# Expert weights of the second turn by plain loads, third turn's gate loads ahead of the token gather

### Which function is being tuned?

```python
hid = jax.nn.silu(jnp.einsum('nd,edf->nef', x, w_gate)) * jnp.einsum('nd,edf->nef', x, w_up)
y = jnp.einsum('nef,efd->nd', hid * gates[..., None], w_down)
```

### What does the change do?

The second turn's up matrix of lane 1 and both its down matrices are loaded by the sync queue with plain DMAs into the same slots as before: the up matrix once the first turn's up product is done, the down matrices once its down product is done. They count on semaphores of their own. The first turn on GpSimd is written out as `first_turn`: after the first gate product it issues the two indirect loads of the third turn's gate matrices, then the gather of the second turn's tokens, the clearing scatter, the third turn's gather and the first turn's scatter. Before, the gather came first, then the gate loads, the clearing scatter, and the second turn's up and down loads. The second turn on GpSimd, and the later ones, keep their order; only their counts differ.

```diff
+        down_ahead_in, DOWN_AHEAD0 = cleared_d, 32
...
                 if isinstance(it, int) and it == 1:
-                    pe.wait_ge(up_ahead_in, UP_AHEAD0 + 32 * layer + 32)
-                    pe.wait_ge(e["up_in"], 16)
+                    pe.wait_ge(up_ahead_in, UP_AHEAD0 + 48 * layer + 48)
                     second_up(e["up"])
                     return
...
-                weights(W_DOWN, "down_in", it)
+                if isinstance(it, int) and it == 0:
+                    weights(W_DOWN, "down_in", it)
+                elif isinstance(it, int) and it == 1:
+                    pe.wait_ge(down_ahead_in, DOWN_AHEAD0 + 32 * layer + 32)
+                else:
+                    pe.wait_ge(e["down_in"], 32 * it - 32)
...
             def turn(it, again, more):
-                at = 2 if not isinstance(it, int) else (1, 2)[it]
-                after = 2 if isinstance(it, int) and it == 0 else 0
-                wait_turn(pool, e["gate"], it + 1, e_route, 6 * layer + 6)
-                if isinstance(it, int) and it == 0:
-                    pool.wait_ge(e_route, 6 * layer + 6)
-                    gather(1, 1)
-                    load_of([slot[:, 2 * W_GATE + lane, :] for lane in range(LANES)], full_at[:, :, 2],
-                            W_GATE, e["gate_in"], 2)
-                    clear_last(3)
-                elif not isinstance(it, int):
-                    load(it + 1, W_GATE, e["gate_in"], it * IDX + at)
+                if not isinstance(it, int):
+                    wait_turn(pool, e["gate"], it + 1, e_route, 6 * layer + 6)
+                    load(it + 1, W_GATE, e["gate_in"], it * IDX)
...
+            def first_turn():
+                third_gate = [slot[:, 2 * W_GATE + lane, :] for lane in range(LANES)]
+                pool.wait_ge(e["gate"], 1)
+                load_of(third_gate, full_at[:, :, 2], W_GATE, e["gate_in"], 1)
+                pool.wait_ge(e_route, 6 * layer + 6)
+                gather(1, 2)
+                clear_last(3)
+                pool.wait_ge(e["xp"], 2)
+                gather(2, 4)
+                pool.wait_ge(e["put"], 16)
+                pool.wait_ge(e["y_sb"], 2)
+                scatter(0, 5)
...
-            turn(0, False, True)
+            first_turn()
             turn(1, True, True)
...
+            def second(m, lane, landed):
+                at_row = ((layer * E + LANES + lane) * 3 + m) * P
+                sp.dma_start(slot[:, 2 * m + lane, :], a["w_x"][at_row:at_row + P, :]).then_inc(landed, 16)
+
+            sp.wait_ge(moe[layer]["up"], 1)
+            second(W_UP, 1, up_ahead_in)
+            sp.wait_ge(moe[layer]["y_ps"], 1)
+            for lane in range(LANES):
+                second(W_DOWN, lane, down_ahead_in)
```

More of the change, by code:

```diff
@@ L2122, in gate_up @@
                 else:
-                    pe.wait_ge(e["up_in"], 32 * it - 16)
+                    pe.wait_ge(e["up_in"], 32 * it - 32)
                 product(w_of[W_UP], W_UP, e["up"])
@@ L2263, in load_of, with indexed @@
                 ready(count)
+                indexed(dst, m, landed, only)
+            def indexed(dst, m, landed, only):
                 for lane in only:
@@ L2270, in load @@
                 rows = load_at[:, m, :, bass.ds(it, 1)].rearrange("p l n -> p (l n)")
-                only = range(LANES)
-                if m == W_UP and isinstance(it, int) and it == 1:
-                    only = range(1, LANES)
                 if m == W_UP and isinstance(it, int) and it == 2:
                     rows = full_at[:, :, 1]
-                load_of([slot[:, 2 * m + lane, :] for lane in range(LANES)], rows, m, landed, count, only)
+                load_of([slot[:, 2 * m + lane, :] for lane in range(LANES)], rows, m, landed, count)
             def clear_last(count):
@@ L2303, in turn @@
                 wait_turn(pool, e["up"], it + 1, e_route, 6 * layer + 6)
-                load(it + 1, W_UP, e["up_in"], it * IDX + after + at + 1)
+                load(it + 1, W_UP, e["up_in"], it * IDX + 1)
                 if more:
                     wait_turn(pool, e["xp"], it + 2, e_route, 6 * layer + 6)
-                    gather(it + 2, it * IDX + after + at + 2)
+                    gather(it + 2, it * IDX + 2)
                 wait_turn(pool, e["y_ps"], it + 1, e_route, 6 * layer + 6)
@@ L2309, in turn @@
                 if more:
-                    load(it + 1, W_DOWN, e["down_in"], it * IDX + after + at + 3)
+                    load(it + 1, W_DOWN, e["down_in"], it * IDX + 3)
                 wait_turn(pool, e["put"], it * 16 + 16, e_route, 6 * layer + 6)
                 wait_turn(pool, e["y_sb"], it * 2 + 2, e_route, 6 * layer + 6)
-                scatter(it, it * IDX + after + at + 2 + 2 * more)
+                scatter(it, it * IDX + 2 + 2 * more)
                 if not more:
-                    load(it + 1, W_DOWN, e["down_in"], it * IDX + after + at + 3)
+                    load(it + 1, W_DOWN, e["down_in"], it * IDX + 3)
@@ L2361, in moe_sync @@
             wait_turn(sp, e["gate"], n, e_route, 6 * layer + 3)
-            wait_turn(sp, e["down_in"], n * 32 - 32, e_route, 6 * layer + 3)
+            wait_turn(sp, e["down_in"], n * 32 - 64, e_route, 6 * layer + 3)
             wait_turn(sp, e["put"], n * 16, e_route, 6 * layer + 3)
```

### What does the profiler show before the change?

The page is one execution under the profiler, slowest core; times in us unless marked ns, Lnnn a source line. Parts: engine busy times, 40 slices in busy tenths (PEclk is TensorE's granted clock), DMA queues, the critical chain, the costliest instruction groups (busy, mean ns, idle before and its releaser), DMA issues.

```text
span 1377.2 us, 17432 instructions
## 1 busy us (share of the span) xinstructions
PE 1252.4 (91%) x6023; PEld 708.3 (51%) x6023; DVE 464.8 (34%) x1147; ACT 313.9 (23%) x659; POOL 343.2 (25%) x344
## 2 busy tenths in 40 slices
PE   3989999999999799989898989999999988989876
PEld 1447667667768566434333345666666643333223
DVE  1453564664663324301010135433334340100014
ACT  2323334324323125110010032111111510100002
POOL 0051231232221002323333310324222222334211
PEclk9889999999998899999999999999999999999998
DMA  9865435536625445899989955344336389999993
GB/s 377 342 230 211 145 147 216 198 93 225 226 57 218 152 187 212 347 392 394 405 330 426 381 230 214 96 119 146 101 118 248 152 333 392 382 423 402 426 394 138
DMA packets 92769, 351.96 MB, mean 256 GB/s; under 512 B 29157, under 2 KB 66853, under 8 KB 73792
## 3 DMA queue, kind: packets, MB, share of 16 engines
q1 hardware_dynamic: 71472, 171.86, 34.2%
q0 software_dynamic: 19008, 175.64, 31.4%
q10 hardware_dynamic: 2256, 4.02, 0.8%
HBM read 374.47 MB, written 21.60 MB: 288 GB/s over the span
## 4 chain that ended last, share of the span: by engine, by line
PE 70%; DMA 17%; DVE 5%; ACT 3%; issue 3%; POOL 2%; SPq 0%; POOLq 0%; DVEq 0%; ACTq 0%
DMA slot<-in_w_x,widx 12%; PE bank L1462 12%; PE bank L2093 9%; PE bank L2149 9%; PE bank L830 8%; PE bank L1378 6%; PE bank L925 3%; PE bank L838 3%; PE bank L367 3%; DMA slot<-in_ada_w 2%; PE bank L950 2%; PE bank L887 2%; PE bank L898 2%; PE bank L941 1%; PE bank L850 1%
## 5 line engine op out<-in xcount | busy, mean ns | idle before, releaser
L2093 PE MATMUL bank<-slot,wide 128*64 128x512 f32 x1088 | 247.9, 612 | 15.6 <-DMA slot<-in_w_x,widx 15.6
L2093 PEld LDWEIGHTS bank<-slot,wide 128*64 128x64 f32 x1088 | 84.2, 141 | 172.9 <-issue 148.2
L1462 PE MATMUL bank<-wide,slot 128*128 128x384 f32 x512 | 169.4, 487 | 0.0
L2149 PE MATMUL bank<-slot,wide 128*64 128x512 f32 x608 | 139.2, 611 | 22.2 <-DMA slot<-in_w_x,widx 14.0
L1462 PEld LDWEIGHTS bank<-wide,slot 128*128 128x128 f32 x512 | 95.6, 190 | 63.6 <-issue 1.1
L830 PE MATMUL bank<-wide,slot 128*128 128x384 f32 x384 | 126.0, 488 | 0.0
L2265 POOL DMA_INDIRECT slot<-in_w_x,widx x96 | 96.3, 1003 | 60.1 <-POOL widx L2262 41.2
L2228 DVE TENSOR_TENSOR wide<-wide,bank 128x512 f32<-128x512 f32 x19 | 13.1, 688 | 261.1 <-PE bank L2093 236.7
L830 PEld LDWEIGHTS bank<-wide,slot 128*128 128x128 f32 x384 | 72.3, 190 | 55.2 <-issue 5.9
L2149 PEld LDWEIGHTS bank<-slot,wide 128*64 128x64 f32 x608 | 47.1, 140 | 102.1 <-issue 86.2
L1378 PE MATMUL bank<-wide,slot 128*128 128x384 f32 x256 | 87.4, 502 | 6.9 <-DMA slot<-in_w_out 6.2
(11 more groups left out here) (358 smaller groups left out, 1743.8 us busy)
## 6 DMA issues: line engine op xcount, KB each, us to landing
slot<-in_ada_w SPq DMA_DIRECT2D x24, 2048.0 KB, 13.7
slot<-in_w_x SPq DMA_DIRECT2D x12, 2048.0 KB, 13.1
slot<-in_gdn_w SPq DMA_DIRECT2D x9, 2048.0 KB, 15.1
slot<-in_mlstm_w SPq DMA_DIRECT2D x16, 1024.0 KB, 6.2
wide<-rows_d SPq DMA_DIRECT2D x32, 384.0 KB, 4.4
wide<-in_w_x SPq DMA_DIRECT2D x6, 1536.0 KB, 18.8
slot<-in_w_out SPq DMA_DIRECT2D x2, 4096.0 KB, 15.2
slot<-inverse_d SPq DMA_DIRECT2D x16, 384.0 KB, 4.1
```

The lines of the kernel that those rows point to most:

```text
L1462: mm = nc.tensor.matmul(bank[:, PROJ_BANK[s], 0:T], slot[:, 0, (s * KD + k) * P:(s * KD + k + 1) * P], hnT[:, k, :], start=(k == 0), stop= ...
L2093: mm = nc.tensor.matmul(bank[lanes[lane], m, :], xgT[:, k * P + lane * CAP:k * P + (lane + 1) * CAP], w[lane][:, k, :], start=(k == 0), st ...
L2149: mm = nc.tensor.matmul(bank[lanes[lane], 5 + h, :], hidT[:, k * P + lane * CAP:k * P + (lane + 1) * CAP], w_of[W_DOWN][lane][:, k, h * 51 ...
```

### How fast was the old version?

| | |
|---|---|
| median of 3 runs | 1386.56 us (1383.26 to 1386.69) |
| profiled execution | 1379.17 us, span 1377.2 us |
| PE busy | 1252.4 us (91%) |
| POOL busy | 343.2 us (25%) |
| software queue (q0, all indirect DMAs) | 19008 packets, 175.64 MB, 31.4% of 16 engines |
| hardware queue (q1, plain loads and stores) | 71472 packets, 171.86 MB, 34.2% |
| DMA rate in the slice 550.9 to 585.3 us (first turns, layer 0) | 347 GB/s |
| DMA rate in the slice 585.3 to 619.7 us | 392 GB/s |
| DMA rate in the slice 1101.8 to 1136.2 us (first turns, layer 1) | 392 GB/s |
| first turn's gate product, layer 0 | from 554.32 us, 7.09 us long |
| DMA `slot<-in_w_x,widx` on the chain that ended last | 12% of the span |

### What happened to the run time?

The kernel now needs 1.8% more time.

| | before | after |
|---|---|---|
| median of 3 runs | 1386.56 us | 1407.65 us (1402.2 to 1410.21) |
| ratio after/before, 95% interval | | 1.0184 [1.0152, 1.0216] |
| profiled execution, span | 1379.17, 1377.2 us | 1402.2, 1400.4 us |
| software queue q0 | 175.64 MB, 31.4% | 163.06 MB, 28.6% |
| hardware queue q1 | 171.86 MB, 34.2% | 184.44 MB, 35.9% |

A forecast was written before the change was run, and what follows sets the result against it. The prediction took the matrix engine to be held by weight transfers, not arithmetic, in each mixture-of-experts stage's first two turns. It summed 20 us lost and 12 won to 8 slower, and named 1393 us, range 1379 to 1403.

The forecast's parts named there:

- 20 us lost: First two turns, both stages: gather stalls of 10 and 6 us, plus about 2 us of slow matmuls behind each.
- this mechanism: GpSimd's software queue: small transfers wait for big ones ahead, so the gather behind the gate loads lands near 577 to 582.
- The size of the stall: TensorE's wait for the late gather of the second turn's tokens: 10 us in the first stage, 6 in the second.
- 12 us won: Second turn's up and down products: about 7 us winnable in the first stage, 5 in the second, nearly all by plain loads.
- Slow matmuls behind a stall: Matmuls following the gather stall in each stage: about 2 us lost behind each stall.
- Later turns shift along unchanged: Turns after the first two of each stage: they start later but otherwise stay the same, no size given.

### Why the direction was right and the size wrong

The forecast summed 20 us lost and 12 won to 8 us slower, which from 1386.56 us is 1394.6 us; the time it named was 1393 us (0.5% slower), in a range to 1403. Measured were 1407.65 us, a ratio of 1.0184 [1.0152, 1.0216].

**The main cause is the order in the software queue.** The gather of the second turn's tokens was issued behind 4 MB of gate loads in the same queue, and TensorE stood 14.90 and 12.39 us before the first token turn, against 0.20 us and none before the change. From issue to landing the gather took 19.65 us in the first stage; before the change it took 5.2. With the gather alone put back ahead of the gate loads, and the plain loads kept, the ratio to the kernel before was 1.0025 [0.9991, 1.006] and that wait 0.18 us and none. With the order alone changed, and no plain loads, the ratio was 1.0091 [1.0068, 1.0115], and the gather took 13.5 us. The forecast had read this mechanism from the clearing scatter, which in the kernel before came as late behind the same loads; that step held. Once the gather had landed, the DMA engines stood nearly idle (share 0.02 from 583.10 to 586.50 us), for the loads that follow are issued only behind later products. The Trainium skill, in "DMA: Bandwidth & Descriptors", section "Queues, rings and completion order", has each DMA engine go round between the queues packet by packet, and, for the hardware queues of the sync engine and ScalarE, take a queue's descriptors in ring order. The waits here, 9.98 us with only the order changed, show the same order for the software queue of GpSimd.

**The size of the stall was the failed term.** The forecast took 10 us in the first stage and 6 in the second, 16 in all; measured were 27.3. It let the gather land 14 to 19 us after the first gate load's issue, after the 15.7 us that the scatter behind the same loads took to let the next one follow in the kernel before; measured were 23.7 us. (The 347 GB/s that it put down to the sync queue are the rate of all queues in that slice.) What was left out is a load that the change itself starts: the sync queue issues the second turn's up matrix (2 MB) at 568.22, 14.8 us before the gather has landed. With that load held back until the token turn was done, the waits were 9.95 and 6.27 us, the 16 of the forecast, the gather landed 17.3 us after the first gate load's issue, and the ratio 1.0102 [1.0056, 1.0149]. So some 11 us of the waits belong to that neighbour. By bytes the whole comes out alike, as an estimate: 4.19 MB of gate matrices, 0.52 of the gather and twice 2.10 of up matrices are 8.9 MB, at the 410 GB/s moved from 550 to 570 us some 22 us; the 23.7 us run from the first gate load's issue at 559.33 to the gather's landing at 583.04. With the terms as measured in the profiled executions (27.3 us of stalls and 2.7 of slow matmuls lost, 11.4 won) the forecast's sum gives 18.6 us; the first two turns took 19.1 us more, and the later turns 4.9.

**"12 us won" was right as a number and wrong as a gain of the plain loads.** The forecast credited the plain loads with ending the waits before the second turn's up and down products. These waits did end, 8.1 us and 3.3 us of slow matmuls behind them, but they ended as well in the kernel with only the order changed, which has no plain loads: while TensorE stood at the gather, the transfers caught up. And where nothing stalled at the gather, with the plain loads alone, the up product's waits ended too, yet the second token turn then waited 4.93 and 3.25 us, 8.2 in all, for its own gather, and the first two turns of both stages together took 110.01 us against 109.58. The DMA engines were 0.96 busy in that first stage (0.91 before), and that gather took 25.6 us from issue to landing where it took 13.4 with the down matrices behind it in its own queue. The forecast added up waits as if each transfer had its own bandwidth; here they shared it, and taking loads out of one queue moved the wait to the next consumer. Whether the plain loads gain something with both gathers issued ahead of all large loads was not tried. The Trainium skill, in "Trainium Kernel Development and Optimization", section "Key Constraints", says that transfers from all the issuing queues run on the same 16 DMA engines and interleave, so that issuing from several saves only issue time. The ratio of 1.0025 with the plain loads and the gather first agrees.

**Slow matmuls behind a stall** were put at 2 us a stage. They cost 1.3: the token and hidden turns took 1.97 and 1.06 us where 1.09 and 0.60 are the rule, and the down product behind them was at full rate again. As far as these runs show that was luck: with the plain up load held back, and with the order alone, the waits were shorter and yet the down product behind them also ran slow, 9.10 to 10.03 us instead of 7.09, so a stage lost 3.3 to 4.3 us.

**"Later turns shift along unchanged"** did not hold: they took 1.65 and 3.22 us more in the profiled execution. In the second stage they took 194.06, 194.12 and 194.64 us in the kernels with both the plain loads and gate loads ahead of the gather, and 190.84, 190.91 and 190.40 in the kernel before, with the order alone and with the plain loads alone. Of the 3.22 us, 1.8 are a longer busy time of TensorE (168.43 us against 166.63), the rest longer waits of TensorE. One execution of each is too little to name a cause; it stays open.

### What carries over to other kernels?

Before a large load is moved ahead of a small transfer in one queue, ask who waits for the small one: here 0.5 MB that TensorE needed next paid for 4 MB that it needed two turns later. Where the DMA engines are as busy as in these stretches (0.91 to 0.96), expect a wait removed at one consumer to come back at another, as 8.1 us did here, so sum the bytes due before each consumer rather than the waits. Count the loads that the change itself starts earlier among the neighbours.

### What was not expected of the hardware?

In the last 8 us of the 14.90 us stall the granted TensorE clock was already at its lower level (1.2 GHz, 0.50 of full), it was 0.53 in the 12 small matmuls behind it, and full again (2.4 GHz) with the down product. The kernel after, by stretch, columns as in the stage table:

```profile
575.00:583.00 8.00, 0.00 (x0) 0.00 (x0) 0.00 (x0) 0.00 (x0) 0.00 (x0) 0.50 0.87 363
583.10:586.50 3.40, 2.81 (x12) 2.40 (x12) 0.69 (x1) 1.16 (x2) 0.53 (x2) 0.53 0.02 10
586.60:593.00 6.40, 6.40 (x30) 2.21 (x32) 0.00 (x0) 0.00 (x0) 0.59 (x1) 1.00 0.25 70
```

The kernel before shows the other way round at its 4.33 us wait: full clock while TensorE stood, the lower level in the up product's first 3.8 us.

```profile
586.70:590.90 4.20, 0.00 (x0) 0.00 (x0) 0.00 (x0) 0.56 (x1) 1.21 (x2) 1.00 0.96 408
591.00:594.80 3.80, 3.80 (x10) 1.34 (x12) 0.00 (x0) 0.00 (x0) 0.00 (x0) 0.55 1.04 444
595.00:599.00 4.00, 4.00 (x21) 1.55 (x18) 0.00 (x0) 0.00 (x0) 0.00 (x0) 1.00 1.04 438
```

In these two executions a stall three times as long thus cost no more in slow matmuls than the short one: 1.3 us against some 1.7, the up product's 8.72 us (590.95 to 599.67) less the ordinary 7.0. It is no rule: with the order alone changed, the lower level held for the 12 small matmuls behind the 9.98 us stall and for the start of the down product (0.50 from 586.80 to 590.00 us), which took 9.10 us, and the stall cost 3.3 us in slow matmuls.
